# Angle tables of a state-space layer: from forty short VectorE operations to eight GpSimd operations over all groups

### What does this kernel compute?

```python
def _s5(u, a_re, a_im, log_dt, b_re, b_im, c_re, c_im, d, w_glu):
    ...
    dt = jnp.exp(log_dt.astype(f32))[:, None]
    mag = jnp.exp(dt * are)
    ang = dt * aim
    abar_r, abar_i = mag * jnp.cos(ang), mag * jnp.sin(ang)
    ...
    _, _, s_r, s_i = lax.associative_scan(_complex_combine, (a_r, a_i, bu_r, bu_i), axis=1)
```

### What does the change do?

The angles of all eight groups are computed on GpSimd, in eight chained operations of 128 x 1024, in place of five operations of 128 x 128 for each group on VectorE. Position and frequencies are read as broadcast operands, since they now vary within one operation; the products go through a new buffer `angt`. GpSimd does this behind its `vm` memset, which waits for the last `h_lo`. ScalarE's tables wait for one signal instead of eight. The operations and their order of rounding are otherwise the same in kind: multiply, round to the nearest whole turn, subtract, add the low part, clip.

```diff
--- before.py
+++ after.py
@@ -159,6 +159,7 @@
         sst = at("sst", [P, 2, NS5, P], F32, 75)
         hkr = at("hkr", [P, NS5, P], F32, 83)
         dall = at("dall", [P, 2, NS5, 5, 32], F32, 87)
+        angt = at("angt", [P, NS5, P], F32, 111)
         uj = at("uj", [P, 2, 4, P], F32, 97)
         pq = at("pq", [P, 2, L], F32, 97)
         u4 = at("u4", [P, NS5, P], F32, 101)
@@ -421,7 +422,6 @@
         DVE_COLS = 1280
         PE_COLS = ((1280, 1792), (1792, 2048))
         C_AT, B_AT = 4, 5
-        ANG_AT = {1: (0,), 2: (1, 2, 3), 5: (4, 5, 6, 7)}
         VIN_AT = (8, 10)
         KM_AT = (9, 12)
         Y5_AT = (14, 17)
@@ -613,6 +613,24 @@
             pool.wait_ge(s_hlo, KB)
             nc.gpsimd.memset(vm[:, :, :, MD], 1.0).then_inc(s_pad, 1)
 
+            def angles():
+
+                def step(n):
+                    return tpos[:].unsqueeze(1).broadcast_to([P, NS5, P]), bcast(n, P)
+
+                r = tab_c[:]
+                tt(r, *step(c_(THP)), ALU.mult)
+                ts(r, r, MAGIC, None, ALU.add)
+                ts(r, r, MAGIC, None, ALU.subtract)
+                tt(angt[:], *step(th_hi_r[:].bitcast(F32)), ALU.mult)
+                tt(r, angt[:], r, ALU.subtract)
+                tt(angt[:], *step(c_(TLO)), ALU.mult)
+                tt(r, r, angt[:], ALU.add)
+                nc.gpsimd.tensor_scalar(r, r, -0.5, 0.5, ALU.max, ALU.min).then_inc(s_ang, 1)
+
+            pool.wait_ge(s_scal, 2)
+            angles()
+
             for h in range(MH):
                 for j in range(NT):
                     pool.wait_ge(s_mp, NT * h + j + 1)
@@ -681,7 +699,7 @@
 
             def tables():
 
-                act.wait_ge(s_ang, NS5)
+                act.wait_ge(s_ang, 1)
                 A(tab_s[:], tab_c[:], ACT.Sin, scale=TURN).then_inc(s_tab, 1)
                 link(A(tab_c[:], tab_c[:], ACT.Abs))
                 A(tab_c[:], tab_c[:], ACT.Sin, bias=halfpi[:, 0:1], scale=-TURN).then_inc(s_tab, 1)
@@ -1086,15 +1104,6 @@
             V.tensor_scalar(c_(TLO), c_(TLO), 1.0 / TWO_PI, None, ALU.mult).then_inc(s_scal, 1)
             dve.wait_ge(s_scal, 2)
 
-            def angles(i):
-
-                r = tab_c[:, i]
-                ts(r, tpos[:], sp[:, THP, i:i + 1], MAGIC, ALU.mult, ALU.add)
-                ts(r, r, MAGIC, None, ALU.subtract)
-                stt(r, tpos[:], f_hi[:, i:i + 1], r, ALU.mult, ALU.subtract)
-                stt(r, tpos[:], sp[:, TLO, i:i + 1], r, ALU.mult, ALU.add)
-                V.tensor_scalar(r, r, -0.5, 0.5, ALU.max, ALU.min).then_inc(s_ang, 1)
-
             def coefficients():
 
                 dve.wait_ge(s_trig, 2)
@@ -1487,9 +1496,6 @@
                 if t == 1:
                     coefficients()
                     dve.wait_ge(s_const, 6)
-                if t in ANG_AT:
-                    for i in ANG_AT[t]:
-                        angles(i)
                 if t == 3:
                     b_block(3)
                     b_block(2)
```

### What did one profiled run look like?

The page is one execution under the profiler, slowest core; times in us unless marked ns, Lnnn a source line. Parts: engine busy times, 40 slices in busy tenths (PEclk is TensorE's granted clock), DMA queues, the critical chain, the costliest instruction groups (busy, mean ns, idle before and its releaser), DMA issues.

```text
span 864.0 us, 10537 instructions
## 1 busy us (share of the span) xinstructions
PE 837.9 (97%) x3932; PEld 677.0 (78%) x3932; DVE 442.3 (51%) x713; ACT 322.5 (37%) x475; POOL 45.6 (5%) x74
## 2 busy tenths in 40 slices
PE   6989999999999899999999999999999999999996
PEld 3668888877887677787888788888888888888886
DVE  6789876246679755326863454333333333323222
ACT  5635444433223444342334543333333332222231
POOL 5300000000000000000002100000000000000110
PEclk9999999999999999999999999999999999999999
DMA  9833222358785112115323233333333333323322
GB/s 359 255 82 97 74 74 74 86 164 270 247 292 171 49 50 74 50 55 165 97 77 120 72 97 98 97 96 96 94 93 96 92 96 88 110 86 92 107 68 97
DMA packets 149372, 100.67 MB, mean 117 GB/s; under 512 B 11072, under 2 KB 142552, under 8 KB 148312
## 3 DMA queue, kind: packets, MB, share of 16 engines
q1 hardware_dynamic: 149128, 100.14, 38.2%
q10 hardware_dynamic: 208, 0.05, 0.0%
HBM read 97.03 MB, written 2.10 MB: 115 GB/s over the span
## 4 chain that ended last, share of the span: by engine, by line
PE 87%; DVE 5%; DMA 3%; ACT 2%; issue 1%; SPq 1%; DVEq 0%; ACTq 0%
PE bank L1699 26%; PE bank L1701 25%; PE bank L1700 25%; DMA raw<-in_w_in 3%; PE bank L1846 1%; PE bank L1942 1%; PE bank L1866 1%; PE bank L1877 1%; DVE wlo L1188 1%; PE bank L1921 1%; PE bank L1967 1%; PE bank L1933 1%; ACT whi L698 1%; PE bank L1918 0%; PE bank L1818 0%
## 5 line engine op out<-in xcount | busy, mean ns | idle before, releaser
L1699 PE MATMUL bank<-h_lo,whi 128*128 128x512 f32 x712 | 286.3, 402 | 3.4 <-DVE wlo L1188 2.5
L1700 PE MATMUL bank<-h_hi,whi 128*128 128x512 f32 x712 | 279.2, 392 | 0.0
L1701 PE MATMUL bank<-h_hi,wlo 128*128 128x512 f32 x712 | 279.0, 392 | 0.0
L1699 PEld LDWEIGHTS bank<-h_lo,whi 128*128 128x128 f32 x712 | 135.0, 190 | 37.2 <-issue 6.8
L1701 PEld LDWEIGHTS bank<-h_hi,wlo 128*128 128x128 f32 x712 | 135.0, 190 | 29.1
L1700 PEld LDWEIGHTS bank<-h_hi,whi 128*128 128x128 f32 x712 | 135.1, 190 | 28.1 <-issue 1.2
L698 ACT ACTIVATE whi<-raw 128x1024 fp32r<-128x1024 f32 x60 | 63.4, 1058 | 169.5 <-PE bank L1701 124.6
L1188 DVE TENSOR_TENSOR wlo<-raw,whi 128x1024 fp32r<-128x1024 f32 x60 | 73.3, 1223 | 100.3 <-ACT whi L698 100.2
L1701 PE MATMUL bank<-a_hi,wlo 128*128 128x512 f32 x176 | 68.5, 389 | 0.0
L1699 PE MATMUL bank<-a_lo,whi 128*128 128x512 f32 x176 | 68.5, 389 | 0.0
L1700 PE MATMUL bank<-a_hi,whi 128*128 128x512 f32 x176 | 68.5, 389 | 0.0
(11 more groups left out here) (335 smaller groups left out, 984.7 us busy)
## 6 DMA issues: line engine op xcount, KB each, us to landing
raw<-in_ffn_w SPq DMA_DIRECT2D x60, 512.0 KB, 3.8
raw<-in_w_in SPq DMA_DIRECT2D x44, 512.0 KB, 4.0
slab<-in_mod_w SPq DMA_DIRECT2D x32, 512.0 KB, 5.8
modA<-in_mod_w SPq DMA_DIRECT2D x4, 1024.0 KB, 10.7
modB<-in_mod_w SPq DMA_DIRECT2D x4, 1024.0 KB, 18.1
raw<-in_w_out SPq DMA_DIRECT2D x8, 512.0 KB, 3.6
raw<-in_ffn_w SPq DMA_DIRECT2D x8, 384.0 KB, 3.2
xtok<-in_x SPq DMA_DIRECT2D x4, 512.0 KB, 5.2
```

What stands on the lines that cost most here:

```text
L1699: mm(dst, w_h, m_l, start=first, stop=False)
L1700: mm(dst, w_h, m_h, start=False, stop=False)
L1701: return mm(dst, w_l, m_h, start=False, stop=last)
```

### What were the times without the change?

| what | before |
|---|---|
| median of 3 runs | 864.96 us (862.87 to 865.06) |
| profiled execution: its own time, and its span | 865.76 us, 864.0 us |
| TensorE busy over the span | 837.9 us (97%) |
| VectorE / ScalarE / GpSimd busy | 442.3 / 322.5 / 45.6 us |
| VectorE busy in 45 to 75 us | 27.69 of 30 us |
| last low half of the normalised input (`h_lo`) written, and GpSimd's `vm` memset behind it | 45.0 us, 45.14 us |
| chain of coefficient operations on VectorE (128 x 8 each) | 47.48 to 51.5 us |
| TensorE done with chunk 3 | 60.3 us |
| matmuls of chunk 4: apart, up to 66.5 us, and after | 0.43 us, 0.23 us |
| granted clock in 60 to 65, 65 to 70, 70 to 75 us (1 is 2.4 GHz) | 0.79, 0.86, 1.00 |
| ScalarE's first table operation | 73.0 us |
| first read of a table (`s5_rotate`) | 97.3 us |
| GpSimd memset of 128 x 1024 float32 | 0.95 us |

### What was predicted before the run?

TensorE was taken to bound the stretch; GpSimd and VectorE taking turns would make chunk 4 ready at about 72.2 instead of 62.7 us, costing TensorE 9.5 us, clock loss unchanged: 874.5 us, range 867 to 879.

### Faster or slower?

The edit cost 0.86% of the run time.

| | before | changed |
|---|---|---|
| median (runs) | 864.67 us (6) | 872.09 us (6), 871.27 to 874.39 |
| ratio to before, 95% interval | | 1.0086 [1.0073, 1.0100] |
| profiled execution: its own time, span | 865.76 us, 864.0 us | 871.82 us, 870.1 us |
| TensorE / VectorE / ScalarE / GpSimd busy | 837.9 / 442.3 / 322.5 / 45.6 us | 837.3 / 443.5 / 322.2 / 67.3 us |
| TensorE's stop in front of chunk 4 | 2.49 us | 8.49 us |

What follows compares the result with a forecast made beforehand.

Steps and rivals of the forecast that it cites:

- Where the change acts: Stretch before weight chunk 4: TensorE stops once, 2.49 us; removing 6.0 us of angles alone would end stop and 1.6 us slow clock.
- Turns: From about 45.3 us: GpSimd and VectorE alternate, VectorE getting one slot between two GpSimd operations, for short coefficient operations or chunk 3's low half.
- The size of a turn: GpSimd from 46.4 to about 64.5: five operations of 2.4 and three of 1.1 us, 15.3 us in all, as an estimate.
- The clock: Behind TensorE's stop for chunk 4: eight matmuls 0.43 instead of 0.23 us apart, 1.6 us; this loss stays as it is.
- The way out that was named: Engines overlap on small operations or VectorE gets several per gap; chunk 4 ready before 60.3 us, 861 us; faster 0.17.

### Why was the prediction right in direction and size, and which terms were off?

The main cause, stated outright: TensorE can start on weight chunk 4 only when VectorE has written the low half of that chunk. GpSimd's eight operations held VectorE up for 12.0 us before it was written, the angles taken off VectorE there gave back 6.0 us, and TensorE's stop for that chunk went from 2.49 to 8.49 us. The changed kernel took 872.09 us instead of 864.67; 874.5 was forecast, 867 to 879 as the range.

- *Where the change acts.* The forecast said that TensorE bounds the stretch of 45 to 75 us and stops in it only for chunk 4. That held (a wait of 0.19 us aside). With no angles computed anywhere the kernel took 861.93 us against 865.68, a gain of 3.8 us; the forecast had put it at 4.1 us (2.5 of the stop and 1.6 of slow clock).
- *Turns.* The forecast took one pair of overlapping operations in the trace of before as a rule: a VectorE operation with two SBUF inputs waits until GpSimd's tensor-tensor is done. The profile after shows it four times more, with stalls of 1.7 to 2.2 us; a product of 0.28 us took 2.48 us. A fifth tensor-tensor held up a VectorE tensor-scalar, with one input, for 1.58 us: the rule was too narrow there. With the same eight operations added to the kernel before it took 878.24 us against 865.68.
- *The size of a turn.* Here the sum was off. It had 15.3 us of GpSimd work, five operations of 2.4 and three of 1.1 us, and VectorE standing still for all of it. A tensor-tensor of 1,024 columns took 1.9 to 2.0 us undisturbed, so its five cost 9.3 us instead of 12. A tensor-scalar took much longer than the estimated 1.1 us (2.78 us, the clip at the end 3.7), but held VectorE for only 0.7 to 0.8 us near its start, in one case for another 0.34 near its end, and let it run in between, so the three cost 2.7 us instead of 3.3. Together 12.0 instead of 15.3. That the term of the tensor-scalars came out so near is luck: their length was put far too low and the share of it that stops VectorE too high. VectorE had thus finished the coefficients and nearly one of two blocks of B when GpSimd let go of it at about 65.8 us; 3.8 us of its work were left, where the forecast had 7.6.
- *The clock.* The forecast left the clock loss as it was. It grew by 0.7 us: behind the stop 11 steps from one matmul to the next were slow (most of them 0.43 us, against 0.23 later) instead of 8. The length of the stop alone does not set this: with the angles on VectorE and GpSimd's work added as well, the stop was 12.6 us and only 8 steps were slow.
- *The sum of the two profiles.* The changed kernel's low half of chunk 4 ended 6.9 us later (69.63 against 62.73). Of this 0.9 us were there before GpSimd began, 6.0 are the change. With 0.7 us of clock that makes 7.6; where the S5 outputs are multiplied, the distance is 7.6 us (144.3 against 136.7). At the end the spans differ by only 6.1 us, because in this profile the stretch of the forgetting attention (292 to 391 us before) took 97.6 instead of 99.3 us, at a granted clock of 0.98 instead of 0.97. Whether that belongs to the change is open; in the other profiles it took 96.5 to 99.3 us.
- *The way out that was named.* The forecast's other side, 861 us if VectorE were not held up in front of chunk 4, is a real kernel: with the eight operations started behind the low half of chunk 4 and the tables made two steps later it took 860.40 us, ratio 0.9946 [0.9928, 0.9965] to before. VectorE stood still there too (10.1 us in all; a product of 0.42 us took 2.61 us), but TensorE did not wait for it.

The forecast's mechanism is also that of a page. The Trainium skill, "SBUF — State Buffer", section "Who interferes with whom", says that a VectorE instruction with two SBUF inputs contends with a GpSimd one that reads SBUF, and that whichever begins first has the shared pair of ports for the whole instruction. By that rule the three tensor-scalar operations would have cost their full length, at least 2.78 us each by this case's rows, which is 5.6 us more than the 2.7 us measured. The trace agrees for the tensor-tensor, whose stalls end with it, and not for the tensor-scalar, where VectorE's two-input operations ran beside it for about 2 of 2.78 us; the measurement decides. With all eight made tensor-scalar the kernel took 865.29 us, 6.8 us less than the changed one, with GpSimd no less busy (69.8 us over the run against 67.3).

### What carries over to other kernels?

Work moved to GpSimd is not gone from VectorE: ask what VectorE has to write next while GpSimd runs, and count each GpSimd tensor-tensor as a stall of its full length (here 1.9 us for 1,024 columns, against 6.0 us of VectorE work saved in the same stretch). Start such work behind the operation of VectorE that TensorE is about to wait for; here that wait, with ScalarE's tables made two steps later, turned a loss of 7.4 us into a gain of some 5. In a profile look for stretched durations of short operations, as the busy share and the list of idle times do not show this stall.

### What did the hardware show that was not expected?

- A GpSimd tensor-scalar of 128 x 1024 float32 took 2.78 us with one constant and 3.6 to 3.7 us as the clip with two, longer than a tensor-tensor of that size (1.90 us). All these rows lie beside a busy VectorE; none shows the operation alone. The Trainium skill, "GPSIMD Engine Reference", section "Engine selection", calls one-input work roughly line-rate; this case's rows do not agree, while a memset of that size took 0.95 us.
- The same tensor-scalar holds VectorE's operations with two SBUF inputs up for 0.7 to 0.9 us only, near its start, and then leaves them alone. VectorE's own tensor-scalars were held up near its end as well: 0.3 to 0.8 us in the changed kernel and in two variants of it, each time until GpSimd's operation had ended. What GpSimd does in the time between was not tried.
- One-input operations of VectorE stall behind a GpSimd tensor-tensor too: a tensor-scalar of 128 x 8 took 1.75 us instead of 0.17, and with the same work added to the kernel before one of 128 x 128 took 1.99 us instead of 0.29.
- A VectorE tensor-tensor with only one of its inputs in SBUF, the other in TensorE's accumulator bank, did not stall: with GpSimd's work started late, two of them took 0.76 us together from 66.96 us on, beside a GpSimd tensor-tensor that ran from 65.61 to 67.93, and 0.75 us without it. This is a single pair of rows.
